# One layer of a hybrid streaming encoder on 8 cores: the 64 sample tokens get their values first, in f32, and the sums over heads move to two other banks

## The chip, the cores and the metric

The kernel runs on the 8 cores of one Trainium2 chip, all with the same program on different tokens. Nothing is exchanged between the cores. The metric is the device time of the slowest core in microseconds; before the change the median of three runs is 388.15 us (388.1 to 443.41 us). A core has TensorE (PE, matmuls into 8 PSUM banks), VectorE (DVE), ScalarE (ACT), GpSimd (POOL) and a queue of transfers that SyncE (SP) issues. Each engine works through its own list in order and waits on semaphores.

## The reference, cut to what matters

```python
h = rmsnorm(x, norm1_g)
proj = h @ w_in + b_in
q, k, v, glu_a, glu_b, g_attn, g_conv = jnp.split(proj, SPLITS, axis=-1)
q = rmsnorm(q.reshape(b, t, N_HEADS, HEAD_DIM), q_norm_g)
k = rmsnorm(k.reshape(b, t, N_HEADS, HEAD_DIM), k_norm_g)
a = attend(q, k, v) @ w_attn_out              # stick-breaking attention, strictly causal
u = glu_a * jax.nn.sigmoid(glu_b)
c, new_conv = causal_dwconv(u, conv_buf, dw_w, dw_b)          # width 31
c = jax.nn.silu(layernorm(c, cn_g, cn_b)) @ w_conv_out + b_conv_out
x = x + (jax.nn.sigmoid(g_attn) * a + jax.nn.sigmoid(g_conv) * c) @ w_out
up, new_ffn = causal_dwconv(rmsnorm(x, norm2_g) @ w_up, ffn_buf, ffn_dw_w, ffn_dw_b)   # width 3
x = x + (jax.nn.silu(gate) * val) @ w_down    # then a last rmsnorm
```

There are two groups of tokens: a prompt of 1024 and 64 new frames of a running stream ("sample") that also see 2048 cached keys and values. D is 1024, there are 8 heads of 64, and the FFN is 2816 wide. Everything is f32.

## The kernel before

Each core owns 128 prompt tokens and 8 sample tokens. Keys and values it computes for a window of all 1024 prompt tokens and 64 sample tokens, in nine tiles t = 0 to 8: eight of 128 prompt tokens and, as tile 8, the 64 sample tokens. The work of one core runs in this order.

1. **Own tokens.** The projections glu_b (`gb0` to `gb3`) and glu_a (`ga0` to `ga3`) of the core's 200 tokens with history, each 8 f32 matmuls over one chunk of weights of 512 KB (line 1245; a matmul in f32 shows as two records in the trace).
2. **The v stage.** Per tile: a load of x (`load_x`, line 455), squares on ACT (`square`, 625), a tree of sums on DVE (`total`, 951 to 957), the sum over partitions on PE (`stat`, 1221), the inverse root on ACT (633, 635), the scaling on DVE (`norm`, 963), a split into a rounded part and a rest (`hi` on ACT, 640, and `lo` on DVE, 969), and then `v_job` on PE (1235): 24 matmuls of 512 columns, three for each of the 8 slices of D, which make an f32 product out of rounded parts. The weights of v come in four chunks (`C_V`), split in the same way (`weights_hi`, 648, and `weights_lo`, 975). `v_out` on DVE (984) takes the tile out of its bank. Taps of the width-31 convolution (1000, 1003) fill DVE's gaps.
3. **The q and k stage.** Four q jobs (1245, 16 records each), then twelve k jobs of 24 matmuls (1285). After each, ACT writes the biased product and its squares (710, 714, 715), DVE the rest of the squares (`squares_lo`, 1011), PE sums them over a head (`head_sums`, 1296 to 1302; jobs `ns0` to `ns15`), ACT takes the inverse root (722, 726) and DVE scales (`qk_norm`, 1021).
4. **Attention.** Scores of the heads in pairs (`pair_scores`, 1359), gates (1245), scans on DVE (1081), transposes (1380), values (1392, two heads side by side, each of 64 columns of the array), then the sample's scores against the cache (1339).
5. **Output and FFN.** Output projections, 44 up jobs (1245, `xn`), 8 down jobs (1465, 1468) with a square (`sq`, 915), a sum (1496) and at last a square root (917), a reciprocal (1209) and the store.

Order is written by hand: the lists of each engine, SP's list of loads (a ring of 8 slots for weight chunks; `load_chunk(c)` waits until the job that used chunk c - 8 is done), and `jobs()`, which gives each job its PSUM bank. A job waits until the one before it in its bank was read: `bank_free` waits on `read_by`, `ready` on the job's own end.

```python
for m in range(PAIRS):
    out[f"q{m}"] = [(m + 1) % 2]
    if m:
        out[f"ns{m - 1}"] = [2 + (m - 1) % 2]
...
if what == "z":
    out[f"z{u}"] = [[2, 3], [0, 1]][u % 2]
```

So the last two sums over heads, `ns14` and `ns15`, lie in banks 2 and 3, and the first scores `z0` take the same two banks; `v0`, `v2`, ... lie in bank 0, `v1`, `v3`, ... in bank 1, and `q0` in bank 1.

Of the kernel before, what the change touches and what calls it, by code (L numbers as in the profile page):

```python
# [56 lines left out]
C_GB, C_GA, C_V = [0, 1, 2, 3], [5, 7, 8, 10], [4, 6, 9, 11]  # L57
# [82 lines left out]
STAT_IN = {0: {0: 1}, 1: {1: 2, 6: 3}}  # L140
for _t in range(2, NT):
    STAT_IN[_t] = {4: _t + 2} if _t + 2 < NT else {}
TAPS_IN_V = {2: 3, 3: 3, 4: 3, 5: 3, 6: 6, 7: 10, 8: 12}


def jobs():
# [6 lines left out]
    out["stat0"] = [2]  # L153
    for m in range(CT):
        out[f"ga{m}"] = [m % 2]
    for t in range(NT):
        for i in STAT_IN[t].values():
            out[f"stat{i}"] = [2 + i % 2]
        out[f"v{t}"] = [t % 2]
    for m in range(PAIRS):  # L160
        out[f"q{m}"] = [(m + 1) % 2]
        if m:
            out[f"ns{m - 1}"] = [2 + (m - 1) % 2]
# [4 lines left out]
    out[f"ns{4 * PAIRS - 1}"] = [2 + (4 * PAIRS - 1) % 2]  # L168
# [29 lines left out]
def build(nc, a, o):  # L198
    ctx = ExitStack()
    with ctx:  # L200
# [56 lines left out]
        rs200 = place("rs200", [P, UN], zone=z1)  # L257
        kT = place("kT", [P, PAIRS, TW])
# [91 lines left out]
        quarter_done, half_done = sem("quarter_done"), sem("half_done")  # L350
# [30 lines left out]
        for kind, signal, number, step in (  # L381
                ("stat", sd_done, NT, 1), ("v", v_done, NT, 1), ("ga", u_glu, CT, 1), ("q", ksq_done, PAIRS, 1),
# [3 lines left out]
            for i in range(number):  # L386
                read_by[f"{kind}{i}"] = (signal, step * (i + 1))
        for j in range(3 * PAIRS):
            read_by[f"k{j}"] = (ksq_done, PAIRS + j + 1)
# [60 lines left out]
        def _(sp):  # L450
            def load_x(t):
                n = cols_of(t)
                if t >= 3:
                    sp.wait_ge(hlo_done, t - 2)
                sp.dma_start(xst[:, t % 3, :, 0:n], a["xw"][:, D * t:D * t + KT * n].rearrange("p (k n) -> p k n", k=KT)
                             ).then_inc(x_in[t % 3], 16)

            def load_chunk(c):
                old = c - NSLOT
                if old >= 0:  # L460
                    if old in C_V:
                        sp.wait_ge(split_lo, C_V.index(old) + 1)
                    elif W_K <= old < W_GATE:
# [141 lines left out]
        def _(act):  # L605
# [14 lines left out]
            def square(t):  # L620
                n = cols_of(t)
                act.wait_ge(x_in[t % 3], 16 * (t // 3 + 1))
                if t >= 2:
                    act.wait_ge(ssum_done, t - 1)
                act.activation(sq[:, t % 2, :, 0:n], xst[:, t % 3, :, 0:n], ACT.Square).then_inc(sq_done, 1)

            def root(t):

                n = cols_of(t)
                ready(act, f"stat{t}")  # L630
                if t >= 2:
                    act.wait_ge(h_done, t - 1)
                act.activation(sd[:, t % 2, 0:n], out_of(f"stat{t}")[:, 0:n], ACT.Ln, bias=epst[:, 0:1]).then_inc(sd_done, 1)
                act.wait_ge(sd_done, t + 1)
                act.activation(rs[:, t % 2, 0:n], sd[:, t % 2, 0:n], ACT.Exp, scale=-0.5).then_inc(rs_done, 1)

            def hi(t):
                n = cols_of(t)
                act.wait_ge(h_done, t + 1)
                act.activation(hhi[:, :, P * t:P * t + n], xst[:, t % 3, :, 0:n], ACT.Copy).then_inc(hhi_done, 1)  # L640

            def weights_hi(c, s):

                chunk_in(act, c)
                if c >= W_K:
                    ready(act, f"v{NT - 1}")
# [7 lines left out]
            own_root()  # L654
            square(0)
            weights_hi(C_V[0], 0)
            root(0)

# [9 lines left out]
            act.preload_act_table_set(ROOT_SET)  # L668
            hi(0)
            weights_hi(C_V[1], 1)  # L670
            square(1)
            weights_hi(C_V[2], 2)
            root(1)
            weights_hi(C_V[3], 3)
            hi(1)
            square(2)
            root(2)
            square(3)
            hi(2)
            root(3)  # L680
            square(4)
            for t in range(2, NT):
                if t + 1 < NT:
                    hi(t + 1)
                if t + 2 < NT:
                    root(t + 2)
                if t + 3 < NT:
# [218 lines left out]
            for n in range(KT):  # L906
# [3 lines left out]
                if n == KT - 1:  # L910
# [11 lines left out]
        def _(dve):  # L922
# [23 lines left out]
            def total(t):  # L946

                n = cols_of(t)
                x = sq[:, t % 2, :, 0:n]
                dve.wait_ge(sq_done, t + 1)  # L950
                dve.tensor_tensor(x[:, 0:4, :], x[:, 0:4, :], x[:, 4:8, :], ALU.add).then_inc(half_done, 1)
                dve.wait_ge(half_done, t + 1)
                dve.tensor_tensor(x[:, 0:2, :], x[:, 0:2, :], x[:, 2:4, :], ALU.add).then_inc(quarter_done, 1)
                if t >= 2:
                    ready(dve, f"stat{t - 2}")
                dve.wait_ge(quarter_done, t + 1)
                dve.tensor_tensor(ssum[:, t % 2, 0:n], x[:, 0, :], x[:, 1, :], ALU.add).then_inc(ssum_done, 1)

            def norm(t):
                n = cols_of(t)  # L960
                dve.wait_ge(rs_done, t + 1)
                x = xst[:, t % 3, :, 0:n]
                dve.tensor_tensor(x, x, rs[:, t % 2, 0:n].unsqueeze(1).to_broadcast([P, KT, n]), ALU.mult).then_inc(h_done, 1)  # L963

            def lo(t):
                n = cols_of(t)
                dve.wait_ge(hhi_done, t + 1)
                y = slice(P * t, P * t + n)
                dve.tensor_tensor(hlo[:, :, y], xst[:, t % 3, :, 0:n], hhi[:, :, y].bitcast(F32), ALU.subtract).then_inc(hlo_done, 1)
# [9 lines left out]
            def v_out(t):  # L979
                n = cols_of(t)  # L980
                ready(dve, f"v{t}")
                if t == 0:
                    dve.wait_ge(prm_in, 16)
                dve.scalar_tensor_tensor(out=v[0:n, t, :], in0=par("b_v", 0, AW, slice(0, n)),
                                               scalar=par("vvalid", t, 1, slice(0, n)), in1=out_of(f"v{t}")[0:n, :],
                                               op0=ALU.mult, op1=ALU.add).then_inc(v_done, 1)
# [38 lines left out]
            own_norm()  # L1025
            total(0)
            weights_lo(C_V[0], 0)
            norm(0)
            glu_out(0)
            lo(0)  # L1030
            glu_out(1)
            weights_lo(C_V[1], 1)
            total(1)
            glu_out(2)
            weights_lo(C_V[2], 2)
            glu_out(3)
            norm(1)
            weights_lo(C_V[3], 3)
            lo(1)
            total(2)  # L1040
            v_out(0)
            norm(2)
            total(3)
            lo(2)
            norm(3)
            for t in range(2, NT):
                v_out(t - 1)
                if t + 2 < NT:
                    total(t + 2)
                if t + 1 < NT:  # L1050
# [3 lines left out]
                if t + 2 < NT:  # L1054
                    norm(t + 2)
            v_out(NT - 1)
# [587 lines left out]
```

## Time and profile before

| | |
|---|---|
| median of three runs | 388.15 us |
| the profiled execution: its time, its span | 389.9 us, 388.1 us |
| spans of the eight cores | 384.4 to 388.1 us |
| PE busy in the span | 370.0 us (95%) |
| DVE, ACT, POOL busy | 229.3, 185.8, 47.0 us |
| v stage on PE (first `v_job` to first q job) | 34.3 to 87.1 us |
| first pair of scores | 151.3 us |
| first up job | 254.9 us |
| end of the last matmul | 381.2 us |

The span is the time from the first to the last instruction of the slowest core; the execution's own time has 1.8 us more around it, and the median of the runs without a profile is 1.75 us under the profiled time. PE is at work nearly all the time, so what counts is where it waits, how long its work is, and the clock that it is granted. The profile's parts were read in this way: the chain of waits says which work ended last, the timeline of one engine shows each instruction with the idle time before it and what ended that, and the table of windows gives the busy time and the granted clock of a stretch.

### The profile page before, as it was taken

How to read it: one execution, taken by the hardware profiler on the slowest of the kernel's cores; microseconds unless marked ns; L12 is line 12 of the kernel's file. 1: busy time of each engine (PE TensorE's matmuls, PEld its weight loads, DVE VectorE, ACT ScalarE, POOL GpSimd, SP SyncE). 2: the span in 40 equal slices, each digit the busy share in tenths (PEclk: the TensorE clock that was granted, in tenths of full speed). 3: DMA queues.
4: the chain of work that ended last, by engine and by line, in shares of the span. 5: the costliest groups of instructions: out<-in, count | busy, mean ns of one | idle time of the engine just before them, and what ended most of it. 6: DMA issues, size and time to landing. Idle time of an engine off the chain costs nothing.

```text
span 388.1 us, 7357 instructions; the slowest of 8 cores (384.4 to 388.1 us)
## 1 busy us (share of the span) xinstructions
PE 370.0 (95%) x2889; PEld 339.0 (87%) x2889; DVE 229.3 (59%) x460; ACT 185.8 (48%) x393; POOL 47.0 (12%) x112
## 2 busy tenths in 40 slices
PE   7898999999999997999999999999999999999991
PEld 7887777869999995888895989999999999989881
DVE  3458899976888732875563615144444444577773
ACT  4186544308545656487474310343333333655552
POOL 0022021000100000000000000212232323340111
PEclk9999999999999998999999999999999999999998
DMA  7999566305900001999999527997999999999801
GB/s 178 323 324 310 143 206 157 128 0 154 279 4 0 0 3 51 244 325 323 259 309 321 168 68 215 285 280 241 279 259 291 270 283 275 271 288 327 297 2 58
DMA packets 24993, 79.52 MB, mean 205 GB/s; under 512 B 4088, under 2 KB 5240, under 8 KB 24448
## 3 DMA queue, kind: packets, MB, share of 16 engines
q1 hardware_dynamic: 24816, 78.92, 68.7%
q8 instruction: 23, 0.38, 0.4%
q10 hardware_dynamic: 144, 0.14, 0.1%
q14 instruction: 10, 0.08, 0.1%
HBM read 77.43 MB, written 1.62 MB: 204 GB/s over the span
## 4 chain that ended last, share of the span: by engine, by line
PE 75%; DVE 10%; DMA 6%; ACT 5%; issue 2%; SPq 1%; POOL 0%; DVEq 0%; ACTq 0%
PE bank L1245 35%; PE bank L1285 12%; PE bank L1235 9%; DMA ring<-in_wstream 6%; DVE flo L1147 4%; PE bank L1380 2%; PE bank L1359 2%; PE bank L1371 2%; PE bank L1457 2%; PE bank L1392 2%; ACT fhi L846 2%; PE bank L1407 2%; PE bank L1465 2%; PE bank L1339 1%; DVE xst L963 1%
## 5 line engine op out<-in xcount | busy, mean ns | idle before, releaser
L1245 PE MATMUL bank<-xn,ring 128*128 128x140 f32 x656 | 78.3, 283 | 0.0
L1245 PEld LDWEIGHTS bank<-xn,ring 128*128 128x128 f32 x656 | 78.2, 190 | 0.0
L1245 PE MATMUL bank<-h,ring 128*128 128x140 f32 (+1 forms) x544 | 75.2, 295 | 2.5 <-DMA ring<-in_wstream 2.5
L1245 PEld LDWEIGHTS bank<-h,ring 128*128 128x128 f32 x544 | 71.8, 192 | 4.2 <-DMA ring<-in_wstream 2.0
L1184 DVE SCALAR_TENSOR_TENSOR cvt<-bank,prm,cvt 128x138 f32<-128x138 f32 x84 | 30.3, 361 | 40.1 <-ACT cvt L863 38.6
L1003 DVE SCALAR_TENSOR_TENSOR c_sb<-u_sb,prm,c_sb 128x170 f32<-128x170 f32 x120 | 39.0, 397 | 0.0
L1147 DVE TENSOR_TENSOR flo<-ring,fhi 128x1024 bf16<-128x1024 f32 x22 | 25.9, 1220 | 9.6 <-ACT fhi L846 9.6
L1285 PE MATMUL bank<-hhi,whi 128*128 128x384 f32 (+1 forms) x96 | 31.5, 328 | 0.0
L1285 PE MATMUL bank<-hhi,wlo 128*128 128x384 f32 (+1 forms) x96 | 31.3, 326 | 0.0
L1285 PE MATMUL bank<-hlo,whi 128*128 128x384 f32 (+1 forms) x96 | 31.3, 326 | 0.0
L1465 PE MATMUL bank<-gparts,fhi 128*128 128x276 f32 x176 | 29.8, 304 | 0.9 <-POOL gparts L592 0.4
L1235 PE MATMUL bank<-whi,hhi 128*128 128x512 f32 (+1 forms) x72 | 28.9, 401 | 0.0
L861 ACT ACTIVATE ftail<-bank 128x4 f32<-128x4 f32 x42 | 7.3, 173 | 44.3 <-PE bank L1245 44.0
L1235 PE MATMUL bank<-whi,hlo 128*128 128x512 f32 (+1 forms) x72 | 28.1, 391 | 0.0
L1235 PE MATMUL bank<-wlo,hhi 128*128 128x512 f32 (+1 forms) x72 | 28.1, 390 | 0.0
L1465 PEld LDWEIGHTS bank<-gparts,fhi 128*128 128x128 f32 x176 | 23.8, 189 | 2.1 <-ACT fhi L846 1.2
L1081 DVE TENSOR_TENSOR_SCAN run<-sn 128x1025 f32<-128x1025 f32 (+1 forms) x9 | 18.6, 2070 | 11.4 <-ACT sn L748 11.3
L846 ACT ACTIVATE fhi<-ring 128x1024 fp32r<-128x1024 f32 x22 | 21.8, 1044 | 0.7 <-DMA ring<-in_wstream 0.7
L863 ACT ACTIVATE cvt<-bank,prm 128x138 f32<-128x138 f32 x42 | 19.4, 462 | 0.0
L1285 PEld LDWEIGHTS bank<-hhi,whi 128*128 128x128 f32 x96 | 18.0, 188 | 0.0
L1285 PEld LDWEIGHTS bank<-hlo,whi 128*128 128x128 f32 x96 | 18.0, 188 | 0.0
L1285 PEld LDWEIGHTS bank<-hhi,wlo 128*128 128x128 f32 x96 | 18.0, 188 | 0.0
(179 smaller groups left out, 566.2 us busy)
## 6 DMA issues: line engine op xcount, KB each, us to landing
ring<-in_wstream SPq DMA_DIRECT2D x117, 512.0 KB, 5.7
xst<-in_xw SPq DMA_DIRECT2D x8, 512.0 KB, 8.2
ck<-in_ck SPq DMA_DIRECT2D x4, 1024.0 KB, 11.3
cv<-in_cv SPq DMA_DIRECT2D x4, 1024.0 KB, 12.2
x<-in_x SPq DMA_DIRECT2D x2, 400.0 KB, 5.0
prm<-in_prm SPq DMA_DIRECT2D x1, 767.5 KB, 14.7
x<-in_x SPq DMA_DIRECT2D x1, 560.0 KB, 11.1
ring<-in_wstream SPq DMA_DIRECT2D x2, 256.0 KB, 5.7
```

Of the source, the lines that this page charges most:

```text
L846: act.activation(fhi[:, s % NPART, :], chunk(SPLIT[s], 0, KT * P), ACT.Copy).then_inc(fhi_done, 1)
L863: act.activation(cvt[:, i % 3, x, :], src[:, HALO:CN], ACT.Identity, bias=par("ffb", j), scale=par("ffw", FW * j + 2)).then_inc(tap, 1)
L1003: dve.scalar_tensor_tensor(out=c_sb[:, m, :], in0=x, scalar=w, in1=c_sb[:, m, :], op0=ALU.mult, op1=ALU.add).then_inc(tap_done, 1)
L1081: dve.tensor_tensor_scan(run[:, u % 2, SEQ - n:SEQ + 1][:, ::-1], x, x, first, ALU.mult, ALU.min).then_inc(scan_done, 1)
L1147: dve.tensor_tensor(flo[:, s % NPART, :], chunk(SPLIT[s], 0, KT * P), fhi[:, s % NPART, :].bitcast(F32), ALU.subtract).then_inc(flo_done, 1)
L1184: dve.scalar_tensor_tensor(out=y, in0=src[:, k:k + CO], scalar=par("ffw", FW * j + k), in1=y, op0=ALU.mult, op1=ALU.add).then_inc(after_, 1)
L1235: mm = pe.matmul(out_of(f"v{t}")[0:n, :], x[:, k, tok], w[:, k // 2, cols], start=(k == 0 and i == 0), stop=(k == KT - 1 and i == 2))
L1245: mm = pe.matmul(out_of(name)[:, at:at + n], chunk(c, k), x[:, k, :], start=(k == 0), stop=(k == KT - 1))
L1285: mm = pe.matmul(out_of(f"k{j}")[:, 0:c1 - c0], w[:, k // 2, at:at + P], x[:, k, c0:c1], start=(k == 0 and i == 0), stop=(k == KT - 1 and ...
L1359: pe.matmul(z[:, c:c + 512], qT[r, pair, HALO:S0], kT[r, pair, c:c + 512], start=True, stop=True)
L1371: mm = pe.matmul(out_of(f"c{n}")[:, 0:CN], chunk(c, CT * (n % 2) + k), cs[:, k, :], start=(k == 0), stop=(k == CT - 1))
L1465: pe.matmul(out, fhi[:, s % NPART, P * tile:P * tile + P], parts, start=first, stop=False, skip_group_check=True)
```

## The change

- The sample tile (8) goes through the v stage first, as turn 0; the prompt tiles follow as turns 1 to 8. Buffers, semaphore counts and DVE's, ACT's and PE's lists go by turn.
- Its v no longer uses the split parts. POOL multiplies the normed tile by `norm1_g` into a new buffer `hs`, and PE multiplies `hs` with the weight chunks as they lie in the ring, in f32: 16 matmuls of 256 columns, two for each slice of D, the left half of the columns into partitions 0 to 63 of bank 6 and the right half into partitions 64 to 127. `v_out` of this tile is two instructions. The tile is still normed and split, since the k jobs use it.
- SP's loads stand in another order: chunk 3, the sample tile, tile 0, chunks 4 to 11, tiles 1 and 2. `C_GA` and `C_V` are renumbered to go with it. Tile 2 (turn 3) now also waits for `hs`, and a v chunk's slot also for the sample's v.
- `ga2` and `ga3` lie in banks 4 and 5, so do all the sums over heads.
- DVE does `qk_norm(j - 1)` in the middle of the taps of j, where before `qk_norm(j)` stood behind the taps of j; the numbers of taps in the v stage change (40 to 35).
- ACT loads its table for the last square root at down job 1, before at down job 7.

```diff
-C_GB, C_GA, C_V = [0, 1, 2, 3], [5, 7, 8, 10], [4, 6, 9, 11]
+C_GB, C_GA, C_V = [0, 1, 2, 3], [4, 6, 8, 9], [5, 7, 10, 11]
...
+SAMPLE = NT - 1
+TILES = [SAMPLE] + list(range(SAMPLE))
+STAT_IN = {0: {0: 1, 5: 2}}
+for _t in range(1, SAMPLE):
+    STAT_IN[_t] = {4: _t + 2} if _t + 2 < SAMPLE else {}
+TAPS_IN_V = {1: 2, 2: 3, 3: 3, 4: 3, 5: 4, 6: 8, 7: 12}
...
-        out[f"ga{m}"] = [m % 2]
-    for t in range(NT):
+        out[f"ga{m}"] = [[0, 1, 4, 5][m]]
+        if m == 0:
+            out["stat0"] = [3]
+    out[f"v{SAMPLE}"] = [6]
+    for t in range(SAMPLE):
...
-        out[f"ns{PAIRS - 1 + j}"] = [2 + (PAIRS - 1 + j) % 2]
+        out[f"ns{PAIRS - 1 + j}"] = [4 + (PAIRS - 1 + j) % 2]
...
+                if i == 3:
+                    sp.wait_ge(hs_done, 1)
...
             sp.dma_start(prm[:, 0:N_EARLY], a["prm"][:, 0:N_EARLY]).then_inc(prm_early, 16)
+            load_chunk(3)
+            load_x(SAMPLE)
             load_x(0)
-            for c in range(3, 10):
+            for c in range(4, 12):
                 load_chunk(c)
             load_x(1)
-            load_chunk(10)
-            load_chunk(11)
             load_x(2)
...
+            pool.wait_ge(g1_in, 16)
+            pool.wait_ge(h_done, 1)
+            pool.tensor_tensor(hs[:, :, :], xst[:, 0, :, 0:DEC], g1[:, :].unsqueeze(2).to_broadcast([P, KT, DEC]), ALU.mult
+                               ).then_inc(hs_done, 1)
...
-                if n == KT - 1:
+                if n == 1:
                     act.preload_act_table_set(SQRT_SET)
...
-                for _ in range(0 if j < 2 else 2 * CT):
-                    i = next(taps, None)
-                    if i is not None:
-                        tap(i)
-                qk_norm(j)
+                for half in range(2):
+                    if j and half:
+                        qk_norm(j - 1)
+                    for _ in range(0 if j < 2 else CT):
+                        i = next(taps, None)
+                        if i is not None:
+                            tap(i)
+            qk_norm(4 * PAIRS - 1)
...
+            bank_free(pe, f"v{SAMPLE}")
+            pe.wait_ge(hs_done, 1)
+            for k in range(KT):
+                if k % 2 == 0:
+                    chunk_in(pe, C_V[k // 2])
+                for half in range(2):
+                    w = AW // 2
+                    mm = pe.matmul(out_of(f"v{SAMPLE}")[DEC * half:DEC * half + DEC, 0:w], hs[:, k, :],
+                                   chunk(C_V[k // 2], 4 * (k % 2) + 2 * half, w), start=(k == 0), stop=(k == KT - 1),
+                                   skip_group_check=True)
+            done(mm, f"v{SAMPLE}")
```

PE's list from `ga2` to the first prompt tile, before (each row is a run of like instructions, with the semaphores that its first one waits for; `w_in` is a chunk's arrival, `ring` a chunk, `ssum` the sums for `stat`):

```order
L1245 MATMUL bank<-h_72,ring 128x200 [waits w_in0,u_glu]
L1245 MATMUL bank<-h_72,ring 128x200 x7
L1245 MATMUL bank<-h_72,ring 128x200 [waits w_in2,u_glu]
L1245 MATMUL bank<-h_72,ring 128x200 x7
L1221 MATMUL bank<-ssum,ones 128x128 [waits sd200_done,ssum_done,hlo_done,u_glu]
L1235 MATMUL bank<-whi,hhi 128x512 [waits split_lo]
```

The same place now (line 1310 is the sample's v, 1249 `stat`, 1262 `v_job`, 1272 a projection):

```order
L1272 MATMUL bank<-h_73,ring 128x200 [waits w_in1,gbs_done]
L1272 MATMUL bank<-h_73,ring 128x200 x7
L1310 MATMUL bank<-ring,hs 64x256 [waits w_in5,hs_done,sig_glu]
L1310 MATMUL bank<-ring,hs 64x256 x3
L1310 MATMUL bank<-ring,hs 64x256 [waits w_in7]
...
L1310 MATMUL bank<-ring,hs 64x256 [waits w_in3]
L1310 MATMUL bank<-ring,hs 64x256 x3
L1249 MATMUL bank<-ssum,ones 128x128 [waits sd_done,ssum_done,hlo_done,u_glu]
L1262 MATMUL bank<-whi,hhi 128x512 [waits split_lo]
```

The sample's v stands between `ga3` and tile 0, and the `stat` of tile 1 still stands ahead of tile 0's first matmul. At the end of the v stage PE's list now goes from tile 7, in bank 1, to `q0`, in bank 1, whose first matmul waits on `v_done`, the count of the tiles taken out:

```order
L1262 MATMUL bank<-wlo,hhi 128x512
L1262 MATMUL bank<-whi,hlo 128x512
L1272 MATMUL bank<-h_65,ring 128x140 [waits w_in4,v_done,own_done]
L1272 MATMUL bank<-h_65,ring 128x140 x7
L1272 MATMUL bank<-h_65,ring 128x140 [waits w_in5,v_done]
```

The wait on `v_done` was there before too, but tile 8, in bank 0, then stood between. DVE's list at the end of the k stage, before (1011 is `squares_lo`, 1021 `qk_norm`, 1081 the first scan):

```order
L1021 SCALAR_TENSOR_TENSOR kT<-kT,prm,krk 128x384 [waits krk_done]
L1011 TENSOR_TENSOR ksq_parts<-ksq,ksq_parts 128x384 [waits ksq_done,ksq_hi]
L1021 SCALAR_TENSOR_TENSOR kT<-kT,prm,krk 128x384 [waits krk_done]
L1011 TENSOR_TENSOR ksq_parts<-ksq,ksq_parts 128x320 [waits ksq_done,ksq_hi]
L1021 SCALAR_TENSOR_TENSOR kT<-kT,prm,krk 128x320 [waits krk_done]
L1081 SCALAR_TENSOR_TENSOR run<-sn 128x1025 [waits init_done,sn_done]
```

And now (1036 is `squares_lo`, 1046 `qk_norm`, 1109 the first scan):

```order
L1036 TENSOR_TENSOR ksq_parts<-ksq,ksq_parts 128x384 [waits ksq_done,ksq_hi]
L1046 SCALAR_TENSOR_TENSOR kT<-kT,prm,krk 128x384 [waits krk_done]
L1036 TENSOR_TENSOR ksq_parts<-ksq,ksq_parts 128x320 [waits ksq_done,ksq_hi]
L1046 SCALAR_TENSOR_TENSOR kT<-kT,prm,krk 128x384 [waits krk_done]
L1046 SCALAR_TENSOR_TENSOR kT<-kT,prm,krk 128x320 [waits krk_done]
L1109 SCALAR_TENSOR_TENSOR run<-sn 128x1025 [waits init_done,sn_done]
```

The last `squares_lo` (320 columns) has moved ahead of the last but one `qk_norm`.

## Rows read from the trace of the kernel before

**Rows 1.** The page's first line: the span and its spread over the cores.

```profile
span 388.1 us, 7357 instructions; the slowest of 8 cores (384.4 to 388.1 us)
```

**Rows 2.** Timeline of PE, core 0: start us, length us, instruction [idle before, releaser].

```profile
24.63 5.68 PE L1245 MATMUL bank<-h,ring 128*128 128x200 f32 x32 [0.54 <-DMA ring<-in_wstream]
31.40 2.94 PE L1245 MATMUL bank<-h,ring 128*128 128x200 f32 x16 [1.09 <-DMA ring<-in_wstream]
34.32 0.48 PE L1235 MATMUL bank<-whi,hhi 128*128 128x512 f32 x1
```

**Rows 3.** Timelines of ACT and SP: the squares of tile 1, the issue of tile 2.

```profile
30.05 1.06 ACT L625 ACTIVATE sq<-xst 128x1024 f32<-128x1024 f32 x1 [1.79 <-DMA xst<-in_xw]
21.34 0.53 SPq L455 DMA_DIRECT2D xst<-in_xw  x1
```

**Rows 4.** DMA issues, us to landing: tile 2, a tile in mid-stage, the sample tile.

```profile
xst<-in_xw SPq DMA_DIRECT2D x1, 512.0 KB, 13.1
...
xst<-in_xw SPq DMA_DIRECT2D x1, 512.0 KB, 4.3
...
xst<-in_xw SPq DMA_DIRECT2D x1, 256.0 KB, 4.8
```

**Rows 5.** The chain of waits: start us, us, what (xcount); v stage and one pair of values.

```profile
43.20 0.61 DVE sq L951
...
44.80 0.47 PE bank L1221 x2
...
46.05 1.23 DVE xst L963
...
73.29 13.79 PE bank L1235 x60
87.08 3.81 PE bank L1245 x32
...
175.43 1.90 PE bank L1392 x32
```

**Rows 6.** Timeline of DVE: one chunk's weight split, and taking out tile 8.

```profile
36.58 1.42 DVE L975 SCALAR_TENSOR_TENSOR wlo<-ring,g,whi 128x512 fp32r<-128x512 f32 x2
87.11 0.74 DVE L984 SCALAR_TENSOR_TENSOR v<-prm,bank 64x512 f32<-64x512 f32 x1 [1.09 <-PE bank L1235]
```

**Rows 7.** Timelines of PE and ACT at the end of the k stage, core 0.

```profile
148.44 0.40 PE L1300 MATMUL bank<-ksq_parts,bonesr 128*128 128x320 f32 x1
149.97 0.41 PE L1302 MATMUL bank<-ksq_parts,bonesr 128*128 128x320 f32 x1 [1.14 <-DVE ksq_parts L1011]
151.31 2.62 PE L1359 MATMUL bank<-kT,qT 64*128 64x512 f32 x8 [0.93 <-ACT ksd L722]
147.31 0.53 ACT L715 ACTIVATE ksq<-bank,prm 128x320 f32<-128x320 f32 x1
```

**Rows 8.** Windows of core 0, then core 5: busy us by engine, then granted clock, DMA share, GB/s.

```profile
150.00:160.00 10.00, 9.07 (x53) 7.07 (x54) 5.17 (x4) 7.07 (x10) 0.10 (x1) 0.83 0.60 161
...
150.00:155.00 5.00, 4.81 (x33) 3.67 (x34) 2.12 (x2) 4.53 (x7) 0.10 (x1) 1.00 0.67 220
```

**Rows 9.** Timelines of ACT and DVE in the down jobs, core 0.

```profile
354.06 0.32 ACT L915 ACTIVATE sq<-x 128x138 f32<-128x138 f32 x1 [2.21 <-DVE x L1207]
...
379.00 1.28 ACT L911 ACT_TABLE_LOAD   x1
379.62 0.30 DVE L1207 TENSOR_TENSOR x<-bank,x 128x138 f32<-128x138 f32 x1
380.30 0.32 ACT L915 ACTIVATE sq<-x 128x138 f32<-128x138 f32 x1
```

**Rows 10.** The last block of cached keys: SP's issue, us to landing, PE's first use.

```profile
189.92 0.43 SPq L502 DMA_DIRECT2D ck<-in_ck  x1
...
ck<-in_ck SPq DMA_DIRECT2D x1, 1024.0 KB, 13.9
...
205.34 1.06 PE L1339 MATMUL bank<-ck,qblk_s 128*32 128x512 f32 x8
```

More of the change, by code:

```diff
@@ L137, in keys_of, with turn_of @@
     return DEC if UNITS[u] == "new" else SEQ
[L140 to L143, printed above, removed]
+SAMPLE = NT - 1
[4 more added lines that the diff above has]
+TAPS_IN_V = {1: 2, 2: 3, 3: 3, 4: 3, 5: 4, 6: 8, 7: 12}
+def turn_of(t):
+    return TILES.index(t)
 def jobs():
@@ L257, in build @@
         rs200 = place("rs200", [P, UN], zone=z1)
+        hs = place("hs", [P, KT, DEC], zone=z1)
         kT = place("kT", [P, PAIRS, TW])
@@ L387, in build @@
                 read_by[f"{kind}{i}"] = (signal, step * (i + 1))
+        for i, t in enumerate(TILES):
+            read_by[f"stat{t}"] = (sd_done, i + 1)
+            read_by[f"v{t}"] = (v_done, i + 1)
         for j in range(3 * PAIRS):
@@ L654, in _ @@
             own_root()
+            square(SAMPLE)
             square(0)
+            root(SAMPLE)
             weights_hi(C_V[0], 0)
-            root(0)
+            hi(SAMPLE)
             act.preload_act_table_set(SIGMOID_SET)
@@ L668, in _ @@
             act.preload_act_table_set(ROOT_SET)
+            root(0)
+            weights_hi(C_V[1], 1)
             hi(0)
-            weights_hi(C_V[1], 1)
+            weights_hi(C_V[2], 2)
             square(1)
-            weights_hi(C_V[2], 2)
+            weights_hi(C_V[3], 3)
             root(1)
-            weights_hi(C_V[3], 3)
+            square(2)
             hi(1)
-            square(2)
             root(2)
             square(3)
[L679 to L683, printed above, removed]
+            for t in range(1, SAMPLE):
+                if t + 1 < SAMPLE:
                     hi(t + 1)
-                if t + 2 < NT:
+                if t + 2 < SAMPLE:
                     root(t + 2)
-                if t + 3 < NT:
+                if t + 3 < SAMPLE:
                     square(t + 3)
@@ L1025, in _ @@
             own_norm()
+            total(SAMPLE)
             total(0)
+            norm(SAMPLE)
             weights_lo(C_V[0], 0)
+            lo(SAMPLE)
+            glu_out(0)
             norm(0)
-            glu_out(0)
-            lo(0)
             glu_out(1)
             weights_lo(C_V[1], 1)
-            total(1)
+            lo(0)
             glu_out(2)
             weights_lo(C_V[2], 2)
+            total(1)
             glu_out(3)
+            weights_lo(C_V[3], 3)
             norm(1)
-            weights_lo(C_V[3], 3)
+            total(2)
             lo(1)
-            total(2)
-            v_out(0)
+            v_out(SAMPLE)
             norm(2)
[L1043 to L1046, printed above, removed]
+            for t in range(1, SAMPLE):
                 v_out(t - 1)
-                if t + 2 < NT:
+                if t + 2 < SAMPLE:
                     total(t + 2)
-                if t + 1 < NT:
+                if t + 1 < SAMPLE:
                     lo(t + 1)
@@ L1272, in _ @@
                 done(project(f"ga{m}", C_GA[m], h200, UN), f"ga{m}")
-            for t in range(NT):
+                if m == 0:
+                    stat(0)
+            bank_free(pe, f"v{SAMPLE}")
[3 more added lines that the diff above has]
+                    chunk_in(pe, C_V[k // 2])
+                for half in range(2):
+                    w = AW // 2
[3 more added lines that the diff above has]
+            done(mm, f"v{SAMPLE}")
+            for t in range(SAMPLE):
                 v_job(t)
```

124 lines of the change are left out of this document (64 added, 60 removed).

## The prediction, made before the result was known

> **What bounds the kernel now.** I read the spans of the cores first [rows 1]: the slowest has 388.1 us and the fastest 384.4 us, so something costs some cores and not others. Then the chain of waits, which stays on PE nearly throughout: a change pays only where PE waits, works longer than it must, or runs at a lower clock. The chain and PE's timeline show four such places near the edits.
>
> - *The start.* Up to 34.3 us PE waits for weight chunks: 0.54 us ahead of `ga1` and `ga2`, 1.09 us ahead of `ga3`; then the first tile starts [rows 2]. Transfers are the bound.
> - *The v stage.* From 34.32 us to 87.08 us PE does nine jobs of 24 matmuls. The last 60 take 13.79 us [rows 5], 0.23 us each, so a job is 5.52 us, and the sample tile costs as much as a prompt tile.
> - *The end of the k stage.* After the first part of the last head sum (148.44 us) PE waits twice: 1.14 us for DVE's `squares_lo`, which stands behind a `qk_norm`, then 0.93 us for ACT to read bank 3, which `z0` wants [rows 7].
> - *The clock behind it.* Over 150 to 160 us core 0 was granted 0.83 of the clock, while core 5 stayed at 1.00 [rows 8]: after the two waits core 0 fell from 2.4 to 1.2 GHz for a stretch. 10 us at 0.83 is 1.7 us of lost work.
>
> **The front.** SP's queue lands in order. Counted from the first x tile, before it was: tile 0, chunks 3 to 9, tile 1 (ninth), chunks 10 and 11, tile 2 (twelfth). Now: chunk 3, the sample tile, tile 0, chunks 4 to 11, tile 1 (twelfth). So if the sample tile takes a full tile's time, `ga0` and `ga1` have their chunks at the fourth and sixth place as before, `ga1` at 24.63 us [rows 2]; the ninth place landed at 30.05 us [rows 3], so the eighth by interpolation at 28.2 us; the twelfth landed at 21.34 + 13.1 = 34.4 us [rows 3, 4].
>
> `ga2` then runs from 28.2 to 31.05 us (half of 5.68 us for 16 f32 matmuls [rows 2]) and `ga3` to 33.9 us, 0.4 us earlier than before.
>
> *The sample's v* is new. 16 f32 matmuls of 256 columns in two halves of the array. The nearest row is a pair of heads' values: 16 f32 matmuls of 128 columns, each two side by side, in 1.90 us [rows 5]. Twice the columns make 3.8 us. The other bound is one after the other: 5.68 us / 16 for 200 columns [rows 2] is 0.355 us, 0.454 us for 256, 7.3 us in all. I take 3.8 us, since the row has the same halves, K and type; it ends at 33.9 + 3.8 = 37.7 us. What it needs is there: chunk 11 (eleventh place, before 34.4 us), and `hs` from POOL, which stands ahead of work that waits for the sigmoids anyway.
>
> *Tile 0* waits for the `stat` of tile 1 at its first slice and that of tile 2 at its sixth. Tile 1 lands at 34.4 us; square 1.06 us [rows 3], then the sums, 1.60 us from their start to PE's `stat` (43.20 to 44.80 [rows 5]): 37.1 us, no wait behind 37.7. DVE then has `glu_out` (0.4 us) and a chunk's split (1.42 us [rows 6]), so `norm` of tile 1 is at 38.8 to 40.0 us (1.23 us [rows 5]), the sums of tile 2 follow, `stat` at 41.6 us. PE has done 15 matmuls by 41.4 us, so it waits 0.2 us and ends tile 0 at 41.6 + 0.2 + 9 x 0.23 = 43.9 us. Seven more tiles at 5.52 us and five `stat` at 0.2 us end at 83.6 us.
>
> *New wait.* `q0` lies in tile 7's bank, and nothing stands between any more: it waits for `v_out`, 0.74 us [rows 6] and two hand-overs, 0.85 us. All of PE's list is queued behind it. `q0` starts at 84.5 us, before at 87.08: **2.6 us gained**. DVE's last five taps fewer in this stage are made up in the k stage, where ACT and PE leave it idle. With the sample tile at half a tile's time by its bytes (0.8 us instead of 1.6), everything is 0.8 us earlier, 3.4 us; with the halves one after the other it ends at 41.2 us, tile 0 at 47.2 us, and 0.7 us are lost.
>
> A rule of the Trainium skill speaks against moving this load ahead: the page DMA: Bandwidth & Descriptors (Specifications; Why small descriptors are slow) wants at least 512 bytes a piece and puts the overhead of 256-byte pieces at 27%. The sample tile's pieces are of 256 bytes, by the page an estimate of 1.0 us in the queue and a gain of 3.2 us instead of 2.6. The trace is harsher: 4.8 us to landing where a tile of twice the size took 4.3 us [rows 4]; I stay with a full tile's 1.6 us.
>
> **The end of the k stage.** `squares_lo` now stands ahead of `qk_norm(14)`: ready when ACT's squares end at 147.31 + 0.53 = 147.84 us [rows 7], done 0.5 us later, before PE gets to the second part at 148.44 + 0.15 = 148.6 us. `z0` finds banks 2 and 3 long free and `z1` needs only the squares (147.84 us): start at 148.75 instead of 151.31 us [rows 7], **2.55 us gained**. ACT comes with its inverse root and the sigmoid table 1.1 us later against PE than before; its first scores are then read at 151.7 us and PE wants the bank again only at 157.8 us. Without the two waits the fall of the clock has no cause: **1.7 us** on the slowest core, nothing on a core that had none. Its ends are 0 and 2 us (what separates core 0 from the middle of the cores).
>
> **The end.** The table load (1.28 us) stands between two squares. Without it the last square starts when its input is there, 379.62 + 0.30 + 0.04 = 379.96 instead of 380.30 us [rows 9]: **0.3 us**. At down job 1 ACT has 2.21 us of idle time [rows 9] for it.
>
> **What could take it back.** The cache loads wait for the last `qk_norm`, which moves 1.5 us while PE moves 2.55. The last block of keys lands at 189.92 + 13.9 = 203.8 us for a use at 205.34 [rows 10]: 1.5 us of cover, 1.1 us used. I cost it at nothing; without the cover it is up to 1 us.
>
> **Sum.** 2.6 + 2.55 + 1.7 + 0.3 = 7.15 us. The profiled execution goes from 389.9 to 382.7 us (span 388.1 to 380.9); the runs stand 1.75 us under it, so from 388.15 to 381.0 us.
>
> **The rivals.**
> - *No gain from the clock.* Core 0 falls again, at another wait (tile 0 for a `stat`, `q0` for `v_out`), or the runs without a profile had not fallen. For: the runs are 1.75 us under the profiled one. Against: the waits left are each under 1 us, and the start had 1.09 us without a fall. 382.7 us. Chance 0.15.
> - *The halves don't run side by side*, so the change doesn't do what it says. For: both halves stream out of the same chunk. Against: the values [rows 5]. Front -0.7 instead of 2.6: 384.3 us. Chance 0.08.
> - *The sample tile holds up the queue* by as much as its 4.8 us to landing [rows 4], 3.2 us more than taken: up to 384.2 us. Chance 0.08.
> - *Slower than before* by the same queue: every us of it beyond 1.6 delays tile 1, hence tile 0, by one; from 8.8 us on the whole 7.15 us are gone. At 10 us the time is 389.4. Against: 4.8 us is all it took. Chance 0.03.
> - *More than summed*: 0.8 us more in front and 0.3 us more from the clock: 379.8 us, or below. Chance 0.08.
>
> **How the numbers follow.** My forecast has 0.58, with 380.2 to 382.0 us of its own. The range, 379.2 to 384.3 us, takes in both ends of the sample's v, of its load and of the clock. About 2% is what a measurement of this kernel can tell from no change; 2% faster is 380.4 us, just below the forecast. Faster by over 2% is the last rival and half of the forecast, less a little for late keys, 0.36; within 2% the rest of the forecast and the first three rivals, 0.61; slower 0.03.
>
> **What would show it.** In the new profile: the sample's v in about 3.8 us and starting at about 34 us; tile 0 starting at 38 us with a wait under 0.5 us at its sixth slice; `q0` at 84.5 us behind a wait of 0.85 us for DVE; the first pair of scores directly behind the head sum, 62 us after `q0`; granted clock 1.00 from there on in every core, and cores within 2 us of each other; no table load between the last squares. It is wrong if `stat` of tile 1 keeps PE waiting from 34 us on, or if PE waits for cached keys.

## The result and the profile after

The changed kernel takes 383.7 us, median of four runs (382.72 to 383.97), beside 388.35 us before: a ratio of 0.988 with a 95% interval from 0.986 to 0.990. It is faster, but by less than the 2% that I took as the mark of a clear difference. The forecast was 381.0 us; its range of 379.2 to 384.3 us holds the time, the forecast's own 380.2 to 382.0 us does not. Runs above 400 us, in which some cores showed a mean granted clock of about 0.92, are left out everywhere below.

The spans of the cores, from the answer that lists them (core, span, mean granted clock):

```profile
core 0: 380.5 us, clock 0.994
core 1: 378.7 us, clock 0.995
...
core 4: 381.7 us, clock 0.994
core 5: 381.5 us, clock 0.993
```

The spread is 3.0 us (378.7 to 381.7) after 3.7 before [rows 1]; the prediction expected the cores within 2 us of each other. The slowest is now core 4, not core 0; every time stands 1.8 us above the slowest span, as before.

The front, PE's timeline of core 0 (columns as in [rows 2]; line 1272 a projection, 1249 `stat`, 1310 the sample's v, 1262 a prompt tile):

```profile
16.28 5.68 PE L1272 MATMUL bank<-h,ring 128*128 128x200 f32 x32 [0.20 <-DVE h L960]
...
24.95 8.29 PE L1272 MATMUL bank<-h,ring 128*128 128x200 f32 x48
33.16 3.67 PE L1310 MATMUL bank<-ring,hs 128*64 128x256 f32 x32
37.02 0.46 PE L1249 MATMUL bank<-ssum,ones 128*128 128x128 f32 x2 [0.18 <-DVE ssum L977]
37.24 0.48 PE L1262 MATMUL bank<-whi,hhi 128*128 128x512 f32 x1
...
41.28 0.46 PE L1249 MATMUL bank<-ssum,ones 128*128 128x128 f32 x2 [0.36 <-DVE ssum L977]
...
85.04 1.19 PE L1272 MATMUL bank<-h,ring 128*128 128x140 f32 x8 [0.89 <-issue]
```

`ga1` to `ga3` run as one piece of 8.29 us with no wait for a chunk, where [rows 2] had 0.54 and 1.09 us. The sample's v takes 3.67 us, 0.115 us a record for 32 records. `q0` starts at 85.04 us behind 0.89 us of idle time; before it stood at 87.08 us in the chain [rows 5]. What is new on this core is the first row: `gb2` starts at 16.28 us and waits for `h`, the normed own tokens. The chain of waits of core 4 begins with them, and no chunk stands in it ahead of the v stage:

```profile
2.11 6.88 DMA x<-in_x
13.66 1.91 DVE h L960 x2
15.61 5.68 PE bank L1272 x32
```

Behind these rows the chain leaves PE: from 21.5 us to the `stat` of tile 3 at 46.1 us it runs over ACT (table loads, sigmoids) and DVE (weight splits, norms, sums of squares). So the lists of ACT and DVE are close behind PE in the front. On core 1, whose own tokens came early (`gb2` at 14.24 us), PE waits 0.70 us for the sums of tile 1, where core 0 has 0.18 us.

The end of the k stage, PE of core 0, and then core 0's window with its granted clock (the columns of [rows 8]):

```profile
146.67 0.40 PE L1341 MATMUL bank<-ksq_parts,bonesr 128*128 128x320 f32 x1
146.91 0.31 PE L1343 MATMUL bank<-ksq_parts,bonesr 128*128 128x320 f32 x1
147.15 1.99 PE L1400 MATMUL bank<-kT,qT 64*128 64x512 f32 x8
```

```profile
150.00:160.00 10.00, 10.00 (x77) 8.59 (x76) 8.36 (x6) 5.56 (x8) 0.00 (x0) 1.00 0.86 254
```

Both waits of [rows 7] are gone: from the first part of the last head sum to the first scores it is 0.48 us, before 2.87. The scores take 1.99 us instead of 2.62, and the clock is 1.00 where core 0 had 0.83 [rows 8]; it is 1.00 there on all eight cores. The end, DVE and ACT of core 0, answering [rows 9]:

```profile
373.58 0.30 DVE L1235 TENSOR_TENSOR x<-bank,x 128x138 f32<-128x138 f32 x1
373.92 0.32 ACT L935 ACTIVATE sq<-x 128x138 f32<-128x138 f32 x1 [0.97 <-DVE x L1235]
```

From the addition to its square it is 0.34 us, before 0.68.

### The profile page after: what moved, and what is told of

The parts are those of the page before. It is cut to its first block, busy times and chain, and to the rows that moved or that the text cites. A ratio compares the mean times of both kernels' runs of the same rounds, so it can differ in the third digit from the quotient of the medians.

```text
span 381.7 us, 7380 instructions; the slowest of 8 cores (378.7 to 381.7 us)
## 1 busy us (share of the span) xinstructions
PE 365.0 (96%) x2896; PEld 336.9 (88%) x2897; DVE 230.2 (60%) x461; ACT 185.2 (49%) x393; POOL 50.1 (13%) x113
## 4 chain that ended last, share of the span: by engine, by line
PE 72%; DVE 14%; ACT 5%; DMA 4%; issue 3%; SPq 0%; POOL 0%; DVEq 0%; ACTq 0%
PE bank L1272 32%; PE bank L1326 12%; PE bank L1262 7%; DVE flo L1175 4%; PE bank L1506 2%; PE bank L1421 2%; PE bank L1412 2%; PE bank L1498 2%; PE bank L1400 2%; PE bank L1433 2%; DMA ring<-in_wstream 2%; DMA x<-in_x 2%; PE bank L1448 2%; PE bank L1380 1%; ACT fhi L866 1%
## 5 line engine op out<-in xcount | busy, mean ns | idle before, releaser
L1272 PE MATMUL bank<-h,ring 128*128 128x140 f32 (+1 forms) x544 | 73.7, 293 | 1.2 <-issue 1.0
L1272 PEld LDWEIGHTS bank<-h,ring 128*128 128x128 f32 x544 | 70.8, 190 | 2.3 <-issue 1.8
L1262 PE MATMUL bank<-whi,hhi 128*128 128x512 f32 x64 | 25.6, 400 | 0.0
L1262 PE MATMUL bank<-whi,hlo 128*128 128x512 f32 x64 | 25.0, 390 | 0.0
L1262 PE MATMUL bank<-wlo,hhi 128*128 128x512 f32 x64 | 24.9, 390 | 0.0
```

The lines of the kernel that those rows point to most:

```text
L1262: mm = pe.matmul(out_of(f"v{t}"), x[:, k, tok], w[:, k // 2, cols], start=(k == 0 and i == 0), stop=(k == KT - 1 and i == 2))
L1272: mm = pe.matmul(out_of(name)[:, at:at + n], chunk(c, k), x[:, k, :], start=(k == 0), stop=(k == KT - 1))
```

## The experiments

The theory from this profile: the gain is a sum of three places (front, end of the k stage, end), and the clock gives back less than 1.7 us. The rival: the clock gives its 1.7 us in the runs too, and as much is lost somewhere else. All medians are in one table. "Slowest core" is the mean over the runs of the longest span; "other cores" is the mean span of all cores whose mean granted clock is above 0.992. That is a rough mark for a fall of the clock: it finds seven of the eight cores that fell in the profiles of the kernel before and of `front_only`, but also core 0 in the profile of `table_back`, which fell nowhere near the scores.

| kernel | us | ratio to before (95%) | slowest core | cores at or below 0.992 | other cores |
|---|---|---|---|---|---|
| before (20 runs beside the others) | 388.43 | | 386.66 | 51 of 160 | 384.84 |
| changed (both sets of runs) | 383.63 | 0.987 (0.985 to 0.989) | 381.73 | 2 of 64 | 380.71 |
| k_only | 385.27 | 0.992 (0.990 to 0.994) | 383.65 | 4 of 48 | 382.32 |
| front_only (2 runs) | 387.18 | 0.996 (0.994 to 0.999) | 385.40 | 5 of 16 | 383.13 |
| banks_back | 384.91 | 0.991 (0.989 to 0.993) | 383.08 | 1 of 40 | 382.06 |
| order_back | 384.60 | 0.991 (0.989 to 0.992) | 383.04 | 3 of 40 | 381.94 |
| serial | 386.62 | 0.996 (0.994 to 0.997) | 384.94 | 8 of 64 | 383.29 |
| table_back | 384.00 | 0.988 (0.985 to 0.990) | 382.13 | 8 of 48 | 380.95 |
| queue_old | 384.06 | 0.988 (0.985 to 0.990) | 382.07 | 2 of 48 | 380.74 |
| swap | 382.68 | 0.985 (0.983 to 0.986) | 380.84 | 1 of 40 | 379.81 |
| swap_contig | 382.68 | 0.986 (0.984 to 0.987) | 381.03 | 2 of 32 | 379.74 |
| swap_stat | 381.77 | 0.983 (0.981 to 0.985) | 380.02 | 2 of 32 | 378.59 |
| best2 | 381.44 | 0.981 (0.979 to 0.983) | 379.48 | 1 of 40 | 378.27 |

The interval beside "changed" is that of the second set alone. The kernel before was measured three times beside the others: medians of 388.43, 388.55 and 388.34 us.

**The second part alone.** Made from the kernel before:

```diff
-        out[f"ns{PAIRS - 1 + j}"] = [2 + (PAIRS - 1 + j) % 2]
+        out[f"ns{PAIRS - 1 + j}"] = [4 + (PAIRS - 1 + j) % 2]
...
-                qk_norm(j)
+                    if j and half:
+                        qk_norm(j - 1)
```

> The kernel before, with only the second part of the change: the sums over heads in banks 4 and 5, and the last `squares_lo` ahead of the last but one `qk_norm`. My theory (sum of parts): the whole change gains 4.65 us in the runs, as 2.0 in front, 2.4 at the end of the k stage (head sum's first part to first pair of scores 2.87 us before, 0.48 after) and 0.3 at the end, and the fall of the clock was not in the runs that the median is taken from. Then this kernel gains 2.4 us: about 385.95 us beside 388.35, and no core's clock falls behind 148 us. Rival (the clock counts): the slowest core of before fell in the runs too, 1.7 us, and the whole change lost as much elsewhere; then this kernel gains 2.4 + 1.7 = 4.1 us, 384.25 us.

385.27 us, between the two: 3.2 us gained, not 2.4 and not 4.1. The cores without a fall gain 384.84 - 382.32 = 2.5 us, which is about the two waits (2.39 us); the slowest gains 3.0. So the clock counts in the runs, but by some 0.5 to 0.8 us. The theory's premise that the runs had no fall is wrong: 51 of 160 cores are marked before, 4 of 48 here.

**The second part undone.** The same edit backwards, in the changed kernel.

> The changed kernel with the second part undone: sums over heads in banks 2 and 3 again and `qk_norm` behind the taps again. Sum of parts: both waits come back (1.14 us for `squares_lo`, 0.93 us for ACT to read bank 3), 2.4 us, so 386.1 us beside 383.7 of the changed kernel and 388.35 of the one before. The clock counts: the waits bring the fall of the clock back on the slowest core, 2.4 + 1.7 us, 387.8 us. In the profile some cores should show a granted clock under 1.00 behind the two waits, as three cores of the kernel before did.

The slowest core goes back by 3.7 us (381.73 to 385.40) and the others by 2.4; the falls are back. Only two runs stand behind it, so the size is loose, but its profile shows the mechanism. PE of core 3, then the windows of core 3, and the window of core 6 at the same place:

```profile
145.56 0.40 PE L1338 MATMUL bank<-ksq_parts,bonesr 128*128 128x320 f32 x1
147.10 0.42 PE L1340 MATMUL bank<-ksq_parts,bonesr 128*128 128x320 f32 x1 [1.14 <-DVE ksq_parts L1036]
148.44 3.63 PE L1397 MATMUL bank<-kT,qT 64*128 64x512 f32 x8 [0.93 <-ACT ksd L742]
...
159.15 1.99 PE L1397 MATMUL bank<-kT,qT 64*128 64x512 f32 x8
```

```profile
145.00:150.00 5.00, 2.94 (x13) 1.81 (x14) 1.57 (x3) 3.35 (x6) 0.10 (x1) 0.84 0.00 1
150.00:155.00 5.00, 5.00 (x32) 3.37 (x29) 1.67 (x1) 2.92 (x5) 0.00 (x0) 0.82 0.91 225
155.00:160.00 5.00, 5.00 (x38) 4.46 (x38) 4.83 (x4) 2.14 (x4) 0.00 (x0) 1.00 0.99 281
```

```profile
145.00:150.00 5.00, 2.90 (x18) 2.02 (x18) 1.57 (x3) 3.36 (x6) 0.10 (x1) 1.00 0.00 0
```

Two waits of 1.14 and 0.93 us, then the scores at 1.2 GHz (3.63 us instead of 1.99), then 2.4 GHz again. Core 6 had PE busy for as long in the same window (2.90 and 2.94 us of 5) and stayed at 1.00: the same waits throw some cores back and not others. In this profile five of eight fell, in that of the kernel before three (0, 1 and 7).

The price of a fall can be read from the starts of the first two pairs of scores. On core 3 they are 10.71 us apart (148.44 and 159.15 us above), on core 6, which did not fall, 9.06 us:

```profile
148.81 1.99 PE L1397 MATMUL bank<-kT,qT 64*128 64x512 f32 x8 [0.96 <-ACT ksd L742]
...
157.87 1.99 PE L1397 MATMUL bank<-kT,qT 64*128 64x512 f32 x8
```

All eight fallen cores of the two profiles have 10.57 to 10.71 us here, all others 9.06 or 9.07. So a fall costs a core 1.5 to 1.6 us.

**One wait at a time.** `banks_back` undoes only the banks, `order_back` only DVE's order.

> The changed kernel with the sums over heads in banks 2 and 3 again; DVE's new order stays. So only the second of the two waits comes back, ACT reading bank 3 before the first scores, 0.93 us. Theory (each wait has its own price, and a core falls from 2.4 to 1.2 GHz for a stretch only behind both): mean of the cores 0.9 us above the changed kernel's 380.6, slowest core and time by the same, 384.6 us, and no core under 1.00 behind 148 us. Rival (one wait of about 1 us is enough for the fall): cores fall here too, some 1.5 us each, and the time goes to 385.4 us.

> The changed kernel with DVE's order undone (`qk_norm` behind the taps, the last `squares_lo` behind the last but one `qk_norm`); the sums over heads stay in banks 4 and 5. So only the first wait comes back, 1.14 us ahead of the second part of the last head sum. Theory as for the banks alone: 1.1 us more, 384.8 us, and no core falls behind it. Rival: one wait is enough, 385.6 us with some cores under 1.00 behind 147 us.

384.9 and 384.6 us: each wait costs its own price (0.93 and 1.14 us in PE's timeline, 1.35 and 1.2 us on the other cores' mean, which varies by some tenths), and in neither profile did a core leave 1.00 between 146 and 160 us. In the runs 4 of 80 cores are marked, in the changed kernel 2 of 64. So the rival falls: one wait alone brought no fall here, the two close together did. PE of core 0, first of `banks_back`, then of `order_back`:

```profile
147.95 1.99 PE L1400 MATMUL bank<-kT,qT 64*128 64x512 f32 x8 [0.93 <-ACT ksd L742]
```

```profile
147.40 0.41 PE L1340 MATMUL bank<-ksq_parts,bonesr 128*128 128x320 f32 x1 [1.14 <-DVE ksq_parts L1036]
147.74 1.99 PE L1397 MATMUL bank<-kT,qT 64*128 64x512 f32 x8
```

The scores behind either wait take 1.99 us, so the clock stayed at 2.4 GHz.

**The sample's two halves one after the other.**

```diff
-                    mm = pe.matmul(out_of(f"v{SAMPLE}")[DEC * half:DEC * half + DEC, 0:w], hs[:, k, :],
+                    mm = pe.matmul(out_of(f"v{SAMPLE}")[0:DEC, w * half:w * half + w], hs[:, k, :],
```

`v_out` reads them there. This kernel's values for the sample are wrong (why is not shown), so only its time counts; the matmuls are as many and as large.

> The changed kernel, but both column halves of the sample's v go into the same 64 partitions (columns 0 to 255 and 256 to 511 of bank 6), so that they cannot run side by side; the same 16 matmuls. Theory: side by side is what makes 3.67 us of them; one after the other they take 16 x 0.454 = 7.3 us, 3.6 us more, of which the waits of tile 0 and 1 for their `stat` (0.18 + 0.36 + 0.26 us) hide up to 0.8: 386.5 to 387.3 us. Rival: the weight load (the chunk's 128 columns) or the stream sets the pace and not the halves: under 1 us more, below 384.7 us.

386.6 us, 3.0 us more, and PE of core 0 shows 7.12 us:

```profile
32.26 7.12 PE L1310 MATMUL bank<-ring,hs 128*64 128x256 f32 x32
39.31 0.49 PE L1249 MATMUL bank<-ssum,ones 128*128 128x128 f32 x2
```

So the halves do run side by side in the changed kernel (3.67 us). The wait for tile 1's `stat` is gone, which hides part of the 3.45 us (7.12 - 3.67).

**The wait ahead of `q0`.** The profile puts the 0.89 us down to "issue", to nothing it shows.

```diff
-        out[f"q{m}"] = [(m + 1) % 2]
+        out[f"q{m}"] = [m % 2]
...
-        out[f"k{j}"] = [(j + 1) % 2]
+        out[f"k{j}"] = [j % 2]
```

> The changed kernel with one thing more: the q and k jobs start in bank 0 instead of bank 1, so `q0` does not follow tile 7 in its bank. Theory: PE's 0.89 us of idle time ahead of `q0` is the wait for `v_out` of tile 7, so it goes and everything behind comes 0.85 us earlier: 382.85 us. Rival: what `q0` waits for is something else that ends at the same time, its weights or the own tokens, and nothing moves: 383.7 us.

382.68 us, 1.0 us less; `q0` now follows tile 7 without idle time (core 0):

```profile
83.43 0.40 PE L1262 MATMUL bank<-whi,hlo 128*128 128x512 f32 x1
83.66 0.52 PE L1272 MATMUL bank<-h,ring 128*128 128x140 f32 x3
```

So it was the bank, read by `v_out`.

**Small pieces.** On top of `swap`, the sample tile lies in its buffer without gaps:

```diff
-                sp.dma_start(xst[:, i % 3, :, 0:n], a["xw"][...]
+                sp.dma_start(x_of(t), a["xw"][...]
...
+            if t == SAMPLE:
+                return xst[:, i % 3, 0:KT // 2, :].rearrange("p k (h n) -> p (k h) n", h=2)
```

> The changed kernel with q and k starting in bank 0, and with the sample tile's x stored without gaps (64 columns behind 64 columns), so that a partition receives one piece of 2048 bytes and not eight of 256. Theory (small pieces slow the start): in the changed kernel the second half of `gb0` stands behind chunk 0 until 10.2 us on most cores, and everything up to tile 0 follows that without a wait for chunks; with large pieces it comes about 0.5 us earlier: 382.2 us beside 382.7 of the swap alone. Rival (the sample tile is queued behind what the start needs, and its pieces cost nothing there): no change, 382.7 us, only its own landing is sooner.

382.68 us, the same. SP is done with issuing the sample tile and tile 0 much sooner (`swap`, then `swap_contig`, core 0):

```profile
6.04 4.92 SPq L470 DMA_DIRECT2D xst<-in_xw  x2
```

```profile
5.80 1.45 SPq L477 DMA_DIRECT2D xst<-in_xw  x2
```

But the tile lands 10.9 us after its issue, with large pieces 10.55 (means of eight cores), and `gb2` starts at 15.55 and 15.77 us. The pieces cost the time nothing here.

**The place of tile 1 in SP's queue.** Tile 1 is loaded ahead of chunks 10 and 11 again.

> The changed kernel with tile 1 loaded ahead of chunks 10 and 11 again, as in the kernel before, so that these two, the last chunks of v, land some 1.6 us later. Theory (the own tokens set the front, the chunks have room): no wait for a chunk appears ahead of the sample's v on most cores, at most some tenths of a us on cores whose own tokens came early; 383.7 us. Rival (queueing by time of use is what took the chunk waits of the front away): the sample's v waits for chunks 10 and 11, about 1 us on most cores, 384.7 us.

384.06 us and other cores at 380.74 beside 380.71: no difference that stands out of the noise, and no wait for a chunk at the sample's v on any core. No gain of this part of the new order can be seen.

**The table load back at the last down job.**

> The changed kernel with the table load of the last square root back at the last down job. Theory: the load of 1.28 us stands again between the last two squares and PE waits 0.9 us for the last square instead of 0.56: 0.34 us more, mean of the cores 380.9 beside 380.6, time 384.0 us. Rival: the load ends before the square's input in any case and the span is set by the store behind it, no change.

384.0 us; in the profile PE waits 0.89 us for the last square again instead of 0.56. Mean of the other cores 0.24 us more. Within a tenth of the expected 0.34.

**The changed kernel once more**, beside these:

> The changed kernel once more, beside the three that follow and the kernel before. Theory (sum of parts over all cores): its gain on the mean core is 1.6 us in front, 2.3 at the end of the k stage and 0.3 at the end, 4.2 us; on the slowest core about 0.5 to 0.8 more, since before some cores of each run fall to 1.2 GHz for a stretch: 383.7 us beside 388.4. In the profile PE finds every chunk of the projections in place on nearly all cores, and the second of `gb2`'s inputs, the own tokens, sets the front at about 15.7 us as in the kernel before. Rival (the first run was a chance): another gain than 4.4 to 5.0 us.

383.55 us, a gain within the expected 4.4 to 5.0 us; the first result was not chance. PE waited for no chunk from `gb2` on, on any core, and `gb2` starts at 15.68 us.

**A later `stat`.** On top of `swap`, each `stat` one slice later (`swap_stat`: slices 1 and 6 in tile 0, 5 in the others), and then those of tiles 2 and 3 by two slices (`best2`, shown):

```diff
-STAT_IN = {0: {0: 1, 5: 2}}
+STAT_IN = {0: {1: 1, 7: 2}, 1: {6: 3}}
-for _t in range(1, SAMPLE):
-    STAT_IN[_t] = {4: _t + 2} if _t + 2 < SAMPLE else {}
+for _t in range(2, SAMPLE):
+    STAT_IN[_t] = {5: _t + 2} if _t + 2 < SAMPLE else {}
```

> The changed kernel with q and k starting in bank 0, and with each `stat` one slice later in its tile (tile 0: slices 1 and 6 instead of 0 and 5; the others 5 instead of 4). Theory: PE's waits for the sums of tiles 1, 2 and 3 (0.19 + 0.38 + 0.26 us, and 0.22 of tile 5) are taken by the 0.69 us of one slice more, so about 0.8 us are gained: 381.9 us. Rival: DVE's and ACT's work per tile sets the pace there, the later `stat` only moves the wait to the tile's own split parts (`hlo`), and the time stays 382.7 us or grows.

> The changed kernel with q and k starting in bank 0 and every `stat` later still: tile 0 at slices 1 and 7, tile 1 at slice 6, the others at slice 5. Theory: the waits that were left at the sums of tiles 2 and 3 with the `stat` one slice later (0.17 and 0.25 us) go too, 0.4 us: 381.4 us. Rival: now the split parts of tiles 2 and 3 come late and PE waits for `hlo` at the start of their jobs, 381.8 us or more.

381.77 and 381.44 us. PE of core 0, the sums of tiles 2 and 3, in `swap` and then in `best2`:

```profile
40.95 0.46 PE L1249 MATMUL bank<-ssum,ones 128*128 128x128 f32 x2 [0.38 <-DVE ssum L977]
46.46 0.46 PE L1249 MATMUL bank<-ssum,ones 128*128 128x128 f32 x2 [0.26 <-DVE ssum L977]
```

```profile
40.70 0.38 PE L1249 MATMUL bank<-ssum,ones 128*128 128x128 f32 x2
46.07 0.46 PE L1249 MATMUL bank<-ssum,ones 128*128 128x128 f32 x2
```

The waits are gone and nothing took their place. `best2` is 7.0 us faster than the kernel before and 2.2 us faster than the changed one. The last step, 0.33 us from `swap_stat`, is within the noise: from `gb2` to `q0` the profiles show 67.27 and 66.83 us on the mean of the cores, the 0.4 us expected.

## Why the prediction was right and wrong, step by step

The forecast is 2.7 us too low. Two terms of its sum were too large, the front and the clock, and the step from the profiled execution to the runs did not hold. That the wide range still holds the time is in part luck: its upper end was set by the two halves running one after the other, which did not happen.

**Front, 2.6 us forecast, about 1.8 measured.** The forecast followed core 0, and core 0's front before was not like the others'. Its `gb2` started at 14.25 us and then PE waited 2.44 us for chunks in all. Core 3, PE, before:

```profile
16.55 5.68 PE L1245 MATMUL bank<-h,ring 128*128 128x200 f32 x32 [0.20 <-DVE h L940]
...
30.77 2.94 PE L1245 MATMUL bank<-h,ring 128*128 128x200 f32 x16 [0.20 <-DMA ring<-in_wstream]
```

There the own tokens came 2.3 us later and the wait for a chunk was 0.2 us; on the mean of the cores `gb2` started at 15.83 us and PE waited 0.70 us for chunks. So two limits lay close together, and taking the chunks away leaves the other one, the own tokens. On the mean `gb2` to `q0` went from 70.55 us (70.77 in `k_only`) to 68.83, 1.7 to 1.9 us, while the start of `gb2` did not move (15.83 and 15.86). On core 0 alone `q0` gained 2.04 us by the chain's start.

Inside that step: the sample's v was right (3.8 forecast, 3.67 measured, at 33.16 us), tile 0 came at 37.24 instead of 38 us (its wait for the sums of tile 1 hung on DVE, which had a weight split ahead of them, and not on the tile's landing), the wait at its sixth slice is 0.36 us (under 0.5 forecast) and the one ahead of `q0` is 0.89 us (0.85 forecast). Mis-sized was the `stat`: from tile 0's start to tile 7's end (83.76 + 0.39 = 84.15 us) it is 46.9 us, of which 192 matmuls at 0.2275 us are 43.7; six `stat` share the other 3.2, 0.54 us each with their waits, where I had put 0.2. That is why `q0` stands at 85.04 and not at 84.5 us.

**End of the k stage, 2.55 us forecast.** 2.87 - 0.48 = 2.39 us measured in PE's timeline, the two waits as named; `q0` to the first scores is 62.1 us (62 forecast).

**Clock, 1.7 us forecast, 0.8 on the slowest core.** The fall was real, came with the two waits and went with them, and its price on a core that falls was about right: 1.6 us on core 0, whose first two pairs of scores start 10.70 us apart (151.31 and 162.01 us) where unfallen cores have 9.07. (The mean spans of marked and other cores, 386.18 and 384.84 us, differ by less, 1.3 us, as the mark is rough.) What failed is that the whole of it would reach the metric. That is the longest of eight spans that also vary without a fall: the longest stands 1.0 us above the mean in the changed kernel. Where a fallen core no longer leads, another is nearly as late: in the 20 runs before, the longest span of an unmarked core was 386.0 us on the mean, 0.6 us below the longest of all. The slowest core gained 386.66 - 381.73 = 4.93 us and the others' mean 4.13, so the clock is worth the difference, 0.8 us.

**From the profiled execution to the runs, 1.75 us taken off.** This did not hold. The profiled execution, at 389.9 us, lies above all 20 runs (387.59 to 389.53 us): its core 0 had fallen and also came to `q0` 0.5 us later than the mean of the cores (86.92 against 86.37 us). The change takes such causes away, as terms of the sum, so the distance to the runs goes with them; the forecast took it off once more. How much of the 1.75 us is the fall and how much the lateness is not shown. From profiled to profiled execution the gain is 389.9 - 383.5 = 6.4 us of the 7.15 forecast; the changed kernel's profiled execution no longer stands above its median. The first rival ("the runs without a profile had not fallen", 382.7 us, chance 0.15) came nearer in its number, but not by its reason: the runs had fallen (51 of 160 cores marked, 2 of 64 now).

**End, 0.3 us.** 0.34 us in the timeline; `table_back` is 0.24 us longer on the mean of the other cores and 384.00 - 383.63 = 0.4 us in the runs.

**Cached keys.** No wait, as costed: the sample's scores of core 0 run through from 199.54 us.

**The rivals.** The halves run side by side (`serial`), the sample tile holds nothing up (`swap_contig`, no chunk waits), and with that the slower case had no ground. Small pieces: the Trainium skill, page DMA: Bandwidth & Descriptors (Why small descriptors are slow), puts an overhead of 27% on pieces of 256 bytes. No run here shows that figure: the landing was 10.9 us instead of 10.55, with all that was queued ahead in both, and the time did not change, since PE waits for another transfer, the own tokens.

**Sum as measured.** On cores without a fall 1.8 + 2.4 + 0.3 = 4.5 us, against 4.1 by the spans. The profiles say 4.1 too: from `gb2` to the end of the last matmul the five cores that did not fall before took 362.7 us on the mean, the eight of the changed kernel 358.6. On those five the front took 70.4 us and so gained only 1.55, which brings the sum to 4.25; the rest is not placed. The slowest core gained 0.8 us more, 4.9 us; in the runs it is 388.43 - 383.63 = 4.8 us.

## What to carry to other kernels

Look at a wait on all cores before costing its end: where one core waits for chunks and the others for something just as late, the second limit is what remains. Where a profiled execution stands above the runs, find which term of the sum explains that and do not subtract it again. Something that slows a few cores of eight is worth less to the slowest than it costs each, since the next one is close behind.

## What the runs showed of the hardware

- Two waits of PE of 1.14 and 0.93 us, 0.4 us of work between them, were followed by a stretch at 1.2 GHz on some cores (three of eight in the kernel before, five of eight in `front_only`; granted clock 0.66 to 0.82 over 150 to 155 us), at 1.5 to 1.6 us each; either wait alone, and the single 0.89 us ahead of `q0`, on none (one profile of eight cores for each wait alone). What decides between cores with the same waits stays open.
- The time from the start to `gb2` varies between cores and runs from 13.97 to 17.0 us over the profiles of the kernels above, by when the first transfers land. From there to the end of the last matmul the eight cores of the changed kernel differ by only 0.5 us (358.4 to 358.9 us); from that end to the end of the span, with the last store, it is 5.6 to 7.3 us. So the spread of 3 us that is left comes from the first and the last transfers; core 4, the slowest, has the longest end.
- 32 records of f32 matmuls of 256 columns take 3.67 us with the outputs in two halves of the partitions and 7.12 us in one. The Trainium skill, page TensorEngine Tiling (Array Packing), section Theoretical Speedup, states up to twice the speed where a small dimension is at most 64; here it is 7.12 / 3.67 = 1.94.
